# Spreading the recurrent-state work of the sample rows over the first up-projection

## The diff under test

The keys of the sample's linear attention are decayed ahead in two forms: `s_kAT` as before for the scores, and a new `s_kA2`, already multiplied by the decay at the end of each sequence, for the state update. GpSimd multiplies the old state by that decay in place after its cast, and VectorE only adds the product. The 16 state items run one per block in blocks 1 to 16, beside keys (blocks 0 to 7), scores (1 to 8) and values (two groups per block in 9 to 12). Both score halves share one PSUM bank, with a wait on the scores after each half. The PSUM banks of the sample work are dealt out anew, the output addition moves from block 19 to 20, and the norm of the sample rows moves behind the up-projection. GpSimd's issues of key loads, state casts and state loads are interleaved in one loop; the last three up-weight loads are issued after the twelfth state.

```diff
@@ -512,7 +510,7 @@
 
         def pe_sample_hist():
             pe.wait_ge(d_sp(0))
-            p = odd_bank.take(pe, ('sp', 0), xp_set(1))
+            p = long_bank.take(pe, ('sp', 0), xp_set(1))
             for hh in range(2):
                 for c in range(2):
                     o = (hh * 2 + c) * 120
...
         def pe_sample_keys(g):
-            pb = odd_bank.take(pe, ('ks', g), kts_set(g))[:].bitcast(BF16)
+            pb = key_bank.take(pe, ('ks', g), kts_set(g))[:].bitcast(BF16)
             pe.wait_ge(d_k[g % 2](g))
             for bi in range(2):
                 for hc in range(2):
...
@@ -533,24 +531,25 @@
 
             g8 = g // 4
             if g % 4 == 0:
-                for par in range(2):
-                    score_banks.take(pe, ('ss', g8, par), pts_set(g8, par))
-            pp = [banks.tiles[banks.at[('ss', g8, par)]] for par in range(2)]
+                score_bank.take(pe, ('ss', g8), pts_set(g8, 1))
+            p = banks.tiles[banks.at[('ss', g8)]]
             pe.wait_ge(kts_set(g)); pe.wait_ge(in_set(4, 'qx'))
-            for bi in range(2):
-                bq = 2 * g + bi
-                for mc in range(2):
-                    for h in range(4):
-                        rows = slice((h % 2) * 64, (h % 2) * 64 + 64)
-                        col = (bq % 8) * 32 + (mc * 2 + h // 2) * 8
-                        ins = pe.e.matmul(pp[h % 2][:, col:col + 8], lhsT=KTs[g % 2][rows, bi, h // 2, mc * 128:(mc + 1) * 128], rhs=s_qxT[rows, h // 2, bq * 8:bq * 8 + 8], start=True, stop=True)
-                        if bi == 1 and mc == 1 and h >= 2:
-                            ins.then_inc(ss_mm.tick(g, h % 2), 1)
+            for par in range(2):
+                rows = slice(par * 64, par * 64 + 64)
+                for bi in range(2):
+                    bq = 2 * g + bi
+                    for mc in range(2):
+                        for h2 in range(2):
+                            col = par * 256 + (bq % 8) * 32 + (mc * 2 + h2) * 8
+                            ins = pe.e.matmul(p[:, col:col + 8], lhsT=KTs[g % 2][rows, bi, h2, mc * 128:(mc + 1) * 128], rhs=s_qxT[rows, h2, bq * 8:bq * 8 + 8], start=True, stop=True)
+                ins.then_inc(ss_mm.tick(g, par), 1)
+
+                pe.wait_ge(ss_mm(g, par))
 
...
         def pe_sample_chunk():
-            pb = state_banks.take(pe, ('kA', 4, 0), kAk_set(4, 0))[:].bitcast(BF16)
+            pb = score_bank.take(pe, ('kA', 4, 0), kAk_set(4, 0))[:].bitcast(BF16)
             pe.wait_ge(decay_set(4, 3))
             for h in range(4):
-                ins = pe.e.transpose(out=pb[:, h * 128:(h + 1) * 128], in_=s_kAT[:, h, :], identity=idb[:])
+                ins = pe.e.transpose(out=pb[:, h * 128:(h + 1) * 128], in_=s_kA2[:, h, :], identity=idb[:])
             ins.then_inc(kA_T.tick(4, 0), 1)
-            pS = state_banks.take(pe, ('sc', 4, 0), pt_set(4, 0))
+            pS = state_bank.take(pe, ('sc', 4, 0), pt_set(4, 0))
             for h in range(4):
                 ins = pe.e.matmul(pS[:, h * 128:(h + 1) * 128], lhsT=s_kAT[:, h, :], rhs=s_qAT[:, h, :], start=True, stop=True)
             ins.then_inc(sc_mm.tick(4, 0), 1)
...
@@ -603,7 +604,7 @@
             pO = banks.tiles[banks.at[('o', 4, 0)]]
             if i % 4 == 0:
                 pe.e.matmul(pO[:, hs], lhsT=s_vtk[:, hs], rhs=s_PT[:, h, :], start=True, stop=False)
-            pZ = state_banks.take(pe, ('zs', i), s0_add(i))
+            pZ = state_bank.take(pe, ('zs', i), s0_set(i))
             pe.wait_ge(kAk_set(4, 0)); pe.wait_ge(vblk_set(i))
             pe.e.matmul(pZ[:, :], lhsT=s_kAk[:, hs], rhs=vblk[i % 2][:].rearrange("p b v -> p (b v)"), start=True, stop=True).then_inc(zs_mm.tick(i), 1)
             pe.wait_ge(s0b_set(i))
...
             if j == 0:
                 pe_sample_hist()
+                pe_sample_chunk()
+            if j <= 7:
+                pe_sample_keys(j)
             if 1 <= j <= 8:
-                pe_sample_keys(j - 1)
-            if 2 <= j <= 9:
-                pe_sample_scores(j - 2)
-            if 7 <= j <= 10:
-                pe_sample_attn(j - 7)
+                pe_sample_scores(j - 1)
+            if 1 <= j <= 16:
+                pe_sample_state(j - 1)
+            if 9 <= j <= 12:
+                pe_sample_attn(2 * j - 18)
+                pe_sample_attn(2 * j - 17)
+            if j == 9:
+                pe_sample_pool()
             if j == 10:
-                pe_sample_pool(0)
-                pe_sample_pool(1)
                 pe_sample_pool_rows()
-                pe_sample_chunk()
-            if j == 11:
-                for g in range(4, 8):
-                    pe_sample_attn(g)
-            if 12 <= j <= 17:
-                for i in range(16 * (j - 12) // 6, 16 * (j - 11) // 6):
-                    pe_sample_state(i)
-            if j == 18:
+            if j == 17:
                 pe_sample_onorm()
             if j == 19:
                 pe_sample_out()
-            if j == 21:
-                pe_norm('n2', 4, 0, state_banks)
 
 
...
                     pe_norm('n2', t + 1, 1, side_banks)
                 for s in range(4):
                     pe_down(t, s, 0)
+                    if (t, s) == (0, 0):
+                        pe_norm('n2', 4, 0, side_banks)
                     pe_down(t, s, 1)
                     if t == 0:
...
+            if j == 1:
+                act.wait_ge(kA_T(4, 0))
+                act.e.activation(out=s_kAk[:], in_=banks.of('kA', 4, 0)[:].bitcast(BF16)[:, 0:512], func=AF.Copy).then_inc(kAk_set.tick(4, 0), 1)
             if 1 <= j <= 8:
                 act_sample_keys(j - 1)
             if j == 5:
                 act_sample_exp(0)
             if j == 9:
                 act_sample_exp(1)
-            if j == 10:
-                act.wait_ge(kA_T(4, 0))
-                act.e.activation(out=s_kAk[:], in_=banks.of('kA', 4, 0)[:].bitcast(BF16)[:, 0:512], func=AF.Copy).then_inc(kAk_set.tick(4, 0), 1)
-            if j == 11:
+            if j == 13:
                 act.wait_ge(av_mm(7))
                 act.e.activation(out=s_Ra[:, :], in_=banks.of('ao', 4, 0)[:, 256:512], func=AF.Ln).then_inc(ar_set.tick(4, 0), 1)
                 act.wait_ge(ar_set(4, 0))
@@ -999,10 +997,6 @@
             if j == 18:
                 act.wait_ge(decay_set(4, 3))
                 act_onorm(4, 0)
-            if j == 20:
-                act_sq('n2', 4, 0)
-                act_rs('n2', 4, 0, 1)
-                act_scale('n2', 4, 0)
 
 
...
@@ -1076,6 +1070,10 @@
             act_decay_sample()
             for t in range(3):
                 act_up(t)
+                if t == 0:
+                    act_sq('n2', 4, 0)
+                    act_rs('n2', 4, 0, 1)
+                    act_scale('n2', 4, 0)
                 for s in (0, 2):
                     if s or t == 0:
...
         def dve_decay_sample():
             dve.wait_ge(ex_set(4, 3, 1)); dve.wait_ge(in_set(4, 'q')); dve.wait_ge(k1_set(4, 3))
             dve.e.tensor_tensor(out=s_qAT[:], in0=s_QS[:], in1=s_A[:], op=ALU.mult)
-            dve.e.tensor_tensor(out=s_kAT[:], in0=s_K1[:], in1=s_E2[:], op=ALU.mult)
-            dve.e.tensor_copy(out=s_eAe[:], in_=s_A[:].rearrange("p h (b t) -> p h b t", t=8)[:, :, :, 7]).then_inc(decay_set.tick(4, 3), 1)
+            dve.wait_ge(scan_set(4, 3))
+            dve.e.tensor_tensor(out=s_TH[:], in0=s_K1[:], in1=s_E2[:], op=ALU.mult)
+            dve.e.tensor_copy(out=s_eAe[:], in_=s_A[:].rearrange("p h (b t) -> p h b t", t=8)[:, :, :, 7]).then_inc(scan_set.tick(4, 'end'), 1)
+            dve.wait_ge(scan_set(4, 'end'))
+            dve.e.tensor_copy(out=s_kAT[:], in_=s_TH[:])
+
+            dve.e.tensor_tensor(out=s_kA2[:].rearrange("p h (b t) -> p (h b) t", t=8), in0=s_TH[:].rearrange("p h (b t) -> p (h b) t", t=8),
+                                in1=s_eAe[:].rearrange("p h b -> p (h b)").unsqueeze(2).to_broadcast([128, 64, 8]), op=ALU.mult).then_inc(decay_set.tick(4, 3), 1)
 
...
         def dve_s0(i):
             h, b4 = i // 4, (i % 4) * 4
             S = S0f[i % 4][:]
-            dve.wait_ge(d_s0f[i % 4](i)); dve.wait_ge(s0b_set(i)); dve.wait_ge(zs_mm(i))
-            dve.e.tensor_tensor(out=S, in0=S, in1=banks.of('zs', i)[:, :].rearrange("p (b v) -> p b v", b=4), op=ALU.add).then_inc(s0_add.tick(i), 1)
-            dve.wait_ge(s0_add(i)); dve.wait_ge(decay_set(4, 3))
-            dve.e.tensor_tensor(out=S, in0=S, in1=s_eAe[:, h, b4:b4 + 4].unsqueeze(2).to_broadcast([128, 4, 128]), op=ALU.mult).then_inc(s0_set.tick(i), 1)
+            dve.wait_ge(s0b_set(i, 'e')); dve.wait_ge(zs_mm(i))
+            dve.e.tensor_tensor(out=S, in0=S, in1=banks.of('zs', i)[:, :].rearrange("p (b v) -> p b v", b=4), op=ALU.add).then_inc(s0_set.tick(i), 1)
 
...
@@ -1335,40 +1337,36 @@
                         o = (hh * 2 + c) * 120
                         ins = dve.e.tensor_copy(out=xp[:, c, hh * 8:(hh + 1) * 8, 0:15], in_=p[:, o:o + 120].rearrange("p (b r) -> p b r", r=15))
```

(132 more changed lines are left out.)

## What the kernel has to compute

```python
# HGRN2 recurrence, 4 heads, S0 is 128 x 128 per sequence and head
A = cumsum(log_f)                                  # over the 8 new tokens
o = scores @ v + (q * exp(A)) @ S0
S = exp(A_end) * S0 + (k * exp(A_end - A))^T @ v   # written out as new_hgrn_sample
# cross attention, 4 heads of 64, over 256 cached memory rows
p = softmax(q @ mem_k^T * 64 ** -0.5);  o = p @ mem_v
# ConvFFN of the prompt rows, D_FF = 2816
ab = rmsnorm(x) @ w_up;  out = (gelu(conv(a)) * b) @ w_down
```

## Baseline

| | before |
|---|---|
| time, median of 3 runs | 994.63 us (994.36 to 996.06) |
| the profiled execution's own time | 990.69 us |
| its span on the slowest core (core 6) | 989.7 us |
| spans of the eight cores | 980.3 to 989.7 us |
| TensorE busy | 820.6 us (83%) |
| VectorE, ScalarE, GpSimd busy | 538.7, 464.8, 64.5 us |
| TensorE's share of the chain that ended last | 59% |
| ScalarE's first step of a block (L1018) | 776 ns |
| VectorE's two taps (L1408, L1410) and gate (L1396) | 748, 749 and 683 ns |

### Profiler output for the unedited kernel

One profiled execution on the slowest core, in us unless ns is written; L12 is line 12 of the kernel. 1 busy time (PEld: TensorE's weight loads), 2 busy tenths in 40 slices (PEclk: granted clock), 3 DMA queues, 4 the chain that ended last, 5 costly groups with the idle time before them and its releaser, 6 DMA issues.

```text
span 989.7 us, 14382 instructions; the slowest of 8 cores (980.3 to 989.7 us)
## 1 busy us (share of the span) xinstructions
PE 820.6 (83%) x4728; PEld 405.4 (41%) x4812; DVE 538.7 (54%) x1009; ACT 464.8 (47%) x747; POOL 64.5 (7%) x91
## 2 busy tenths in 40 slices
PE   1777498698696878597468799999999999998996
PEld 1344244343342453253123344444444444444662
DVE  2353655755745654444685236674466725666453
ACT  5287467557638652264115334544246423331351
POOL 2014021010000020011240000000000000000000
PEclk9998699899988998798789899999999999999998
DMA  9949999999999989822757323010421013000012
GB/s 235 165 62 182 157 126 151 145 190 135 164 172 129 156 234 337 280 58 69 221 156 232 141 107 107 5 40 1 146 68 43 1 43 128 1 1 2 1 61 104
DMA packets 72024, 117.66 MB, mean 119 GB/s; under 512 B 3895, under 2 KB 49606, under 8 KB 70512
## 3 DMA queue, kind: packets, MB, share of 16 engines
q0 software_dynamic: 43104, 38.31, 30.5%
q1 hardware_dynamic: 28848, 78.43, 25.2%
HBM read 123.19 MB, written 44.95 MB: 170 GB/s over the span
## 4 chain that ended last, share of the span: by engine, by line
PE 59%; DMA 16%; ACT 9%; DVE 8%; issue 6%; SPq 1%; DVEq 0%; ACTq 0%; POOL 0%; POOLq 0%
PE ps L702 16%; PE ps L665 14%; PE ps L669 13%; PE ps L332 6%; DMA x_d<-sb_xr 5%; PE ps L470 3%; DMA sb_xn<-x_d 3%; PE ps L682 2%; DMA sb_win<-w_in 2%; DMA o_hgrn_s<-sb_S0f 1%; DMA sb_xn<-x_tok 1%; DMA sb_xr<-x_tok 1%; DVE sb_mixT L1231 1%; DVE sb_A L1181 1%; ACT sb_hb L760 1%
## 5 line engine op out<-in xcount | busy, mean ns | idle before, releaser
L669 PE MATMUL ps<-sb_hT,sb_wup 128*128 128x512 bf16 x691 | 168.4, 384 | 11.9 <-DVE sb_mT L1396 11.1
L665 PE MATMUL ps<-sb_hT,sb_wup 128*128 128x512 bf16 x682 | 170.8, 391 | 3.9 <-DVE sb_hT L1107 1.7
L1018 ACT ACTIVATE sb_cbuf<-ps,sb_prm 128x512 f32<-128x512 f32 x88 | 68.2, 776 | 194.9 <-PE ps L665 97.5
L702 PE MATMUL ps<-sb_wdn,sb_mT 128*128 128x512 bf16 x685 | 154.5, 383 | 1.4 <-issue 0.2
L332 PE MATMUL ps<-sb_hT,sb_win 128*128 128x512 bf16 x500 | 121.6, 404 | 20.4 <-DVE sb_hT L1107 10.7
L669 PEld LDWEIGHTS ps<-sb_hT,sb_wup 128*128 128x128 bf16 x704 | 69.5, 99 | 97.9 <-issue 18.3
L665 PEld LDWEIGHTS ps<-sb_hT,sb_wup 128*128 128x128 bf16 x704 | 69.2, 100 | 86.1 <-issue 10.9
L702 PEld LDWEIGHTS ps<-sb_wdn,sb_mT 128*128 128x128 bf16 x704 | 68.8, 99 | 81.5 <-issue 3.9
L332 PEld LDWEIGHTS ps<-sb_hT,sb_win 128*128 128x128 bf16 x512 | 52.3, 103 | 85.6 <-issue 32.6
L1410 DVE SCALAR_TENSOR_TENSOR sb_cbuf<-ps,sb_prm,sb_cbuf 128x510 f32<-128x510 f32 x88 | 65.9, 749 | 9.2
L1455 DVE TENSOR_TENSOR sb_xd<-ps,sb_xd 128x512 f32<-128x512 f32 x34 | 23.5, 691 | 85.6 <-PE ps L702 82.7
(11 more groups left out here) (239 smaller groups left out, 989.1 us busy)
## 6 DMA issues: line engine op xcount, KB each, us to landing
up_d<-w_up POOLq DMA_DIRECT2D x22, 512.0 KB, 67.8
sb_wup<-up_d SPq DMA_DIRECT2D x11, 1024.0 KB, 17.9
sb_xd<-x_d SPq DMA_DIRECT2D x17, 512.0 KB, 3.5
y_tok<-sb_xd SPq DMA_DIRECT2D x17, 512.0 KB, 2.6
sb_xn<-x_tok SPq DMA_DIRECT2D x16, 512.0 KB, 10.8
sb_xr<-x_tok SPq DMA_DIRECT2D x16, 512.0 KB, 12.7
x_d<-sb_xr SPq DMA_DIRECT2D x16, 512.0 KB, 12.8
sb_xm<-x_d SPq DMA_DIRECT2D x12, 512.0 KB, 3.9
```

Source lines behind the costliest of these rows:

```text
L665: ins = pe.e.matmul(pa[:, :], lhsT=wup[:, r, kk, o:o + 128], rhs=hT[:, kk, :], start=(kk == 0), stop=(kk == 7))
L669: ins = pe.e.matmul(pb[:, :], lhsT=wup[:, r, kk, 256 + o:256 + o + 128], rhs=hT[:, kk, :], start=(kk == 0), stop=(kk == 7))
L702: ins = pe.e.matmul(p[:, :], lhsT=m, rhs=wdn[:, kk, c * 512:(c + 1) * 512], start=(kk == 0), stop=(kk == 21))
L1018: act.e.activation(out=cbuf[j % 3][:], in_=banks.of('a', t, j)[:, :], func=AF.Identity, scale=cw(2, j), bias=cb(j)).then_inc(c_id.tick(t, ...
```

## A guess before measuring

The prediction took TensorE's progress through the first up-projection to bound the kernel. At most about 42 us to gain, less 18 of added costs, left 24 us: 970 us, 8 in 10 between 958 and 983.

## Timing with the edit

New time over old: 1.0145, so slower.

The changed kernel took 1010.45 us (median of 4 executions, the lowest 1005.83) against 994.5 us for the kernel before on the same chip: ratio 1.0145, 95% interval 1.0111 to 1.0179. One of its four executions, 1071.65 us, had one die at a lower clock and is left out of the ratio; the other three took 1005.83 to 1013.70 us. The forecast was 970 us.

What follows compares the result with a forecast made beforehand.

Steps and rivals of the forecast that it cites:

- One state item per block removes most of these: First up-projection: spreading state items one per block removes most waits and half-clock stretches, out of at most about 42 us.
- the waits for cast states and expanded values: TensorE's named waits in the first up-projection: 23.4 us, of which 15.7 for cast states and 7.7 for expanded values.
- the half-clock matmuls: First up-projection: TensorE at half its clock after long stalls, eight matmuls taking 3.57 us instead of 1.89.
- 42 us: Most that could be had between block 2's b half and the first down-projection matmul: 133.8 us against some 91.
- The key loads behind the state reload: Blocks 4 to 8: GpSimd issues keys behind the state load that waits for an old state's write, costing about 7 us.
- that chain: From block k+2's start through state write to keys of group k+3: 13.5 us for two blocks, 6.7 per block against 4.9.
- taps, gate and addition: VectorE's part of the path from a block's start to the keys of a later group, put at 3 us.
- The waits after each half of the scores: Two score waits in each block with scores, put at some 2 us in all.
- The sample's norm: Sample norm, moved behind the up-projection, delays the first norm of the next tile, about 4 us.
- Late up-weights beside the last states: Up-weights loaded late crowd the last states of the first up-projection, 3 us.
- The first stall: TensorE's first stall in the first up-projection, 10.8 us, was to stay.
- The forecast for a slower end: Key-block waits leave TensorE at half clock until block 16, some 45 us, so about 1000 us; slower had chance 0.05.

## Looking back

### Why the prediction was wrong

**The main cause.** The change gave the state products a single PSUM bank and put one product into every block, while VectorE empties that bank only after it has finished the convolution and the gate of the next block. TensorE waited 20.5 us on the mean core for that addition, ten waits of up to 2.9 us. With the addition moved to the start of VectorE's block, and nothing else changed, the kernel took 0.9901 of the time before instead of 1.0145; with the order kept and a second bank given to the last four products, the three blocks from the second of these products on went from 6.6 to 4.0 us each and the kernel gained 0.8%. The first way gives the whole loss back, the second its share for the four products that it covers, and the second leaves every engine's order as it was; so the cause is shown.

**The step that failed** was "One state item per block removes most of these": the waits for cast states and expanded values and the half-clock matmuls, which were to give most of 42 us. The old waits did go (13.0 and 8.3 us on the mean core, to none and 0.1), but the forecast put nothing against them for the state product itself: it took it that each product could start when TensorE reached it. That term measured 20.5 us. The diff had said otherwise: the take of the bank is freed by the addition of the item before, and the addition is in VectorE's list behind the gate. From product to product 6.35 us pass, where TensorE alone needs about 3.9. By the starts in the trace of block 15 they are 2.4 us from the product to ScalarE's step (the state matmuls and the eight matmuls of the a half lie in it), 0.9 for that step, 1.6 for two taps, 0.6 for the gate, and 0.9 for the addition and up to the next product. The kernel before had three banks in turn for this work and two or three items in one block, so VectorE's lag cost little there. The Trainium skill says in Perfetto Trace Analysis, section Matmuls, that independent matmul groups should rotate through different PSUM banks so that one is emptied while the next is filled; the run with the second bank agrees, 6.6 to 4.0 us per block. In the section Optimization Strategy it names the sign to look for: the same gap repeating on the engine that should be full can mean too little PSUM for the next tile. The trace agrees: gaps of 2.85, 2.42 and 2.42 us ahead of the last three products.

**The key loads behind the state reload.** The forecast said that keys issued behind the reload of a state buffer, and so behind the write of an old state, would cost about 7 us. The mechanism was right; 8.1 us of waits were measured. The agreement in size is partly luck: the terms of that chain add up to 13.7 us and not the 13.5 written down, five blocks at 1.8 us too much each make 9 and not 7, and blocks 3 to 8 took 8.6 us each where the chain gave 6.7. What the loads cost also depends on the late addition: issuing them earlier brought 0.7% in the changed kernel and nothing clear of the noise once the addition was early (0.9896 against 0.9901), and with the addition alone moved their waits fell to 2.2 us. The forecast had put the addition's lateness into this chain, 3 us for "taps, gate and addition", and did not ask what else waits for that addition.

**A second tie of the same kind was missed.** The keys too are transposed into one bank, and the change moved that a block ahead of ScalarE's copy out of it. TensorE waited 6.2 us for the copy, 8.6 us once the other ties were gone. On top of the early addition and the early key loads, moving the copy to the start of ScalarE's block took the kernel from 0.9896 to 0.9802 of the time before, and the stage from 141.1 to 131.1 us. No run moved the copy alone.

**The small terms.** The waits after each half of the scores were put at 2 us. In the trace they take about 7 us of TensorE's time: the 16 small matmuls went from 0.36 to 0.84 us, and about 0.37 us more pass before the state product, 0.9 us in each of 8 blocks. Not all of it is lost, since in the changed kernel the scores were the last thing that the state product waited for in only 3 or 4 of these blocks. This was read from rows; no run takes these waits out. The sample's norm, moved behind the up-projection, was put at 4 us for delaying the norm of the next tile and cost nothing that shows: TensorE's waits for the next tile's norms are 6.0 us before and 5.5 us after (means of the cores). Late up-weights beside the last states, put at 3 us, caused no wait in the changed kernel. With the addition, the key loads and ScalarE's copy of the keys all moved, TensorE waits 1.3 us for up-weights and 2.9 for cast states on the slowest core. The first stall was forecast to stay at 10.8 us; it stayed, 9.7 us before and 6.8 after (means of the cores).

**The forecast for a slower end** was TensorE at half clock through the key blocks and on until block 16, some 45 us, so near 1000 us; slower for any reason had a chance of 0.05. The time came out close to that, for another reason. The granted clock did fall in the key blocks (blocks 3 to 8: 0.98 before, 0.87 after, means of the cores), but it rose in the stretch of the state products (0.82 before in blocks 12 to 17, 0.90 after in blocks 9 to 16), and over the stage it was 0.88 in both kernels. The matmuls of the up-projection were busy for 93.5 us of the stage before and 95.5 after, 2 us more and not 45. With the addition, the key loads and the copy moved, the clock was 0.98 in the key blocks and 0.93 over the stage, and those matmuls took 88.2 us: the clock went with the waits. No run changed it by itself.

**What was right.** The stage was the right one, the time after it is the same to 1.4 us, and the room was there: with the addition, the key loads and the copy moved in their engines' lists, and nothing else, the kernel takes 974.17 us. That this is near the 970 forecast does not confirm the sum: in that kernel the key loads cost nothing where 7 us were booked, and the scores' waits take about 7 where 2 were. The sum described a kernel whose engines keep out of each other's way, and the change did not make that kernel.

### What to carry to other kernels

When work is spread evenly over blocks, look for each buffer it needs at who frees it and where that instruction stands in the other engine's list; with one buffer, the block is as long as the whole path round through both engines. Put the instruction that empties a shared bank at the start of that engine's block, where it has nothing to wait for, or give the bank a partner. Before believing a sum of removed waits, write down one such round trip for every bank that the change gave away: here the state products went from three banks to one, the keys kept their single bank but came a block ahead of the copy that empties it, and both became ties.

### What was not expected of the hardware

Sixteen matmuls of 64x128 by 64x8 take 0.36 us in one run through; with a wait for their own completion after each eight, they take 0.84 us, and the next matmul comes about 0.37 us later. A wait of TensorE on itself is not free even where no other engine is involved. One group of scores in the kernel before (first row) and one with the state product behind it in the changed kernel:

```profile
422.19 0.36 PE L546 MATMUL ps<-sb_s_qxT,sb_KTs 64*128 64x8 bf16 x16
...
425.68 0.35 PE L544 MATMUL ps<-sb_s_qxT,sb_KTs 64*128 64x8 bf16 x8
426.18 0.34 PE L544 MATMUL ps<-sb_s_qxT,sb_KTs 64*128 64x8 bf16 x8
426.88 0.38 PE L609 MATMUL ps<-sb_vblk,sb_s_kAk 128*128 128x512 bf16 x1 [0.37 <-PE ps L544]
```

GpSimd's multiplication of 128x512 fp32 in place took 1.03 us, where VectorE did the same multiplication in 0.69 us in the kernel before; VectorE's additions stayed at 0.68 us. In the changed kernel no wait of TensorE on GpSimd stands among those of the stage.
